# A transformer layer with product-key experts on eight cores: half gathers ahead of the full choice, three gate units moved to VectorE, split norms, tile one-hots moved from GpSimd to VectorE

## The chip, the cores and the metric

The kernel is written for one Trainium2 chip and runs as one program on all 8 of its cores. Each core owns 64 of the 512 latent tokens and computes everything that they need; the cores don't talk to each other. The metric is the device time of the slowest core in microseconds (us); of several runs the median is given.

## The reference: what is computed

One layer with d_model 2048, all in float32. A vector c gives, through SiLU and a matrix w_ada, six modulation vectors (shift, scale, gate of each half; "ada1" below is the first two, "gt2" the last gate).

```python
h = _modulate(_rms(x, g_pre_mix), sh1, sc1)
qa, ka, va, cq, ckv, kpe, ga, gb = _split_in(h @ w_in)
y  = sigmoid(ga) * (natten(qa, ka, va) @ w_branch_a) + sigmoid(gb) * (latent(cq, ckv, kpe) @ w_branch_b)
x  = x + gt1 * _rms(y @ w_out, g_post_mix)
h2 = _modulate(_rms(x, g_pre_ffn), sh2, sc2)
# PEER: 8 heads, two sets of 128 keys each, the best 16 of 256 pairs by head -> 128 experts a token of 16384
idx, gate = top_k_of_pairs(h2 @ w_query, subkeys)
act = gelu(einsum('td,thkd->thk', h2, peer_u[idx]))
x  = x + gt2 * _rms(einsum('thk,thkd->td', gate * act, peer_v[idx]), g_post_ffn)
```

## The kernel before, in words

**Weights.** All weights pass through one ring in SBUF of 16384 float32 columns (eight slots of 1 MiB, `M.w`). `UNITS` (lines 68 to 97) is the list of units in the order in which SP loads them (line 317); `ring_places` gives each its columns and the units of TensorE and of VectorE that must be done before it may be overwritten, and SP waits for these in order. Most units are 1 MiB. TensorE takes its units in the same order, and owns the order of the whole first part: keys (`ka`), own queries (`qa`), values (`va`, `cq`), branch gates, neighbourhood attention (8 head pairs, with gates 8 to 23 between them), latent attention (4 head pairs over 7 turns, with `ML_UNITS` between them), branch projections `wa` and `wb`, output projection `wo` (16 units), expert query `wq` (16 units) and the last units of the last gate, `gt2`.

**Fillers.** 48 units of w_ada (`ADA2`) and the first `GT2_DVE` = 8 of the 16 last-gate units are not multiplied on TensorE. VectorE adds them, scaled by SiLU(c), into `M.acc` (`fill`, line 677), one operation of 128x2048 each. They are strewn through `UNITS` by `fillers(n)`, and VectorE does them at fixed points of its own program (`fill_before`). In the latent attention `ML_FILLERS` says how many come in each turn; VectorE adds a turn's fillers at the end of that turn. The other `GT2_UNITS` = 8 last-gate units are loaded after wq and multiplied by TensorE (line 1422).

**Norms.** The first norm after wo: ScalarE squares the whole 128x1024 row (line 560), TensorE adds the two halves (`square_sum`, 1155), ScalarE takes the root (562), VectorE the reciprocal (826), and then scales and adds in two passes (829, 831); the same pattern gives h2 (564 to 566, 834 to 838) and ends the kernel (648, 650, 1015 to 1020), where SP stores `out` in one piece (319).

**The choice.** Queries and key scores come in two halves j (four heads each): eight wq units, copy (577), transpose, scores, copy (582), then on VectorE two rounds of MAX8, FIND_INDEX8 and MATCH_REPLACE8 and the picking of indices (852 to 893). After both halves `sel_i` is transposed by TensorE (1436), copied to `idx` (899, partition = choice of a head, column = token) and GpSimd may gather.

**Expert rows.** GpSimd gathers, for each of 64 tokens t, the 128 rows of `peer_u` that it chose into one of `SLOTS` = 14 slots of 1 MiB (line 331; gather t + 14 waits for token t's products). The slots lie on memory that other things used: seven are free once the choice is made (`N_EARLY` = 7), the other seven are ring slots, free after the last gt2 unit. TensorE spreads h2 over the partitions (1446), VectorE multiplies and sums two halves a token (988).

**Value rows once per expert.** Experts chosen by more than one token are fetched once: one-hots of each token's expert numbers (`column_one_hots` on GpSimd, 349; `row_one_hots` on VectorE, 930) give, through TensorE, a rank for each distinct expert. From token 18 on each pair of tokens b (b = 0 to 31) looks its places up: TensorE (1491), ScalarE reads them (604, `look_ok`), GpSimd makes two one-hots a token (`slot_one_hots`: `slot_q` 128x128, line 359; `slot_a` 128x64, line 360), ScalarE scales them (613, 623), TensorE adds (1500, 1510). At t = 53 VectorE makes the list `v_idx` (`value_rows`, 961 to 968), and GpSimd gathers `peer_v` by it; TensorE adds the value rows (1455), 64 tiles.

Of the kernel before, what the change touches and what calls it, by code (L numbers as in the profile page):

```python
# [27 lines left out]
P = 128  # L28
# [21 lines left out]
GT2_DVE = 8  # L50
# [23 lines left out]
UNITS += fillers(3) + [("ckv", 6)] + fillers(3) + [("ckv", 7)] + fillers(4) + [("kpe", 0)]  # L74
# [13 lines left out]
ML_FILLERS = (2, 2, 2, 2, 1, FILL, 0)  # L88
# [39 lines left out]
SLOTS = 14  # L128
GROUP = 4
# [19 lines left out]
def build(nc, a):  # L149
# [60 lines left out]
    late_at = region(sel_at, ("sel_i", [P, MPAIRS, 16], F32), ("sel_g", [P, MPAIRS, 16], F32), ("idx", [P, OWN], U32),  # L210
# [1462 lines left out]
```

## Time and profile before

| | |
|---|---|
| median of 3 runs | 1120.54 us (1117.09 to 1209.88) |
| the profiled execution | 1108.27 us |
| its span on the slowest core, core 2 | 1106.4 us (all cores 1098.9 to 1106.4) |
| core 0 in the same execution | span 1105.0 us |
| busy on core 2: TensorE, VectorE, ScalarE, GpSimd | 914.4, 446.5, 200.6, 243.1 us |
| DMA of core 2 | 358.45 MB, mean 324 GB/s |

The span runs from the first to the last instruction of one core in one profiled execution; the time of that execution is a little longer. PE is TensorE, PEld its weight load, DVE VectorE, ACT ScalarE, POOL GpSimd, SPq the queue of SyncE. In brackets behind an instruction stands how long its engine was idle before it and what ended that.

### The profile page before, as it was taken

The numbers are of one execution on the slowest core, as the hardware profiler recorded it, in microseconds if no ns is written. First come the engines' busy times: TensorE is split into PE (matmuls) and PEld (weight loads), VectorE is DVE, ScalarE is ACT, GpSimd is POOL, SyncE is SP. The second block draws the span as 40 slices with busy tenths as digits, with TensorE's granted clock in tenths as the row PEclk, the third lists the DMA queues.
The fourth block names the chain that finished last, engine by engine and source line by source line (L and its number), as shares of the span: only waits on it lengthen the run. The fifth ranks groups of instructions, "written<-read, shape, count | busy, mean of one in ns | idle before, by whom it ended". The sixth has DMA issues, their size and how long they took to land.

```text
span 1106.4 us, 11581 instructions; the slowest of 8 cores (1098.9 to 1106.4 us)
## 1 busy us (share of the span) xinstructions
PE 914.4 (83%) x4398; PEld 452.0 (41%) x4398; DVE 446.5 (40%) x790; ACT 200.6 (18%) x645; POOL 243.1 (22%) x327
## 2 busy tenths in 40 slices
PE   0489999899899999999999765764578776899976
PEld 0134444454344444445575212213335654445432
DVE  3720067554233210222442001565998777900000
ACT  4211112110000000321111002021117876100000
POOL 2000000000000000000000000018968998445520
PEclk9879999999999999999999998985889999689999
DMA  8999999999998999899979999989999999999995
GB/s 264 347 337 339 337 335 339 338 333 334 345 328 287 336 307 319 270 345 342 325 255 342 344 341 335 341 287 324 339 345 324 339 341 334 307 329 340 342 326 214
DMA packets 55527, 358.45 MB, mean 324 GB/s; under 512 B 8920, under 2 KB 9960, under 8 KB 15336
## 3 DMA queue, kind: packets, MB, share of 16 engines
q1 hardware_dynamic: 34416, 236.49, 63.1%
q0 software_dynamic: 18464, 115.97, 31.0%
q10 hardware_dynamic: 2592, 5.25, 1.4%
q8 instruction: 35, 0.57, 0.2%
q14 instruction: 20, 0.16, 0.0%
HBM read 375.44 MB, written 0.52 MB: 340 GB/s over the span
## 4 chain that ended last, share of the span: by engine, by line
PE 47%; DMA 24%; POOL 12%; DVE 9%; issue 6%; ACT 1%; SPq 1%; POOLq 0%; ACTq 0%; DVEq 0%
PE ps L1035 10%; PE ps L1165 8%; POOL slot L331 7%; PE ps L1123 6%; DMA slot<-peer_v,v_idx 5%; PE ps L1076 5%; DMA w<-ka 5%; DVE slot L988 4%; DMA w<-wo 4%; POOL slot_q L359 3%; DMA x_rest<-x_restT 2%; POOL slot_a L360 2%; PE ps L1292 2%; PE ps L1322 2%; DMA w<-wq 2%
## 5 line engine op out<-in xcount | busy, mean ns | idle before, releaser
L331 POOL DMA_INDIRECT slot<-peer_u,idx x64 | 67.1, 1049 | 756.4 <-DVE idx L899 733.5
L677 DVE SCALAR_TENSOR_TENSOR acc<-w,c,acc 128x2048 f32<-128x2048 f32 x56 | 131.6, 2350 | 138.0 <-DMA w<-fill 136.8
L988 DVE SCALAR_TENSOR_TENSOR slot<-slot,ps 128x1024 f32<-128x1024 f32 x128 | 151.2, 1217 | 26.9 <-PE ps L1446 26.4
L1455 PE MATMUL ps<-slot,wz 128*64 128x512 f32 x512 | 116.5, 610 | 10.4 <-DMA slot<-peer_v,v_idx 9.7
L1446 PE MATMUL ps<-h_parts,halves_r 128*128 128x512 f32 x256 | 96.7, 491 | 21.5 <-DVE slot L988 17.4
L1123 PE MATMUL ps<-x_kv,w 128*128 128x448 f32 x256 | 99.6, 548 | 8.7 <-DMA w<-ka 8.7
L1455 PEld LDWEIGHTS ps<-slot,wz 128*64 128x64 f32 x512 | 57.6, 224 | 68.7 <-issue 46.4
L1165 PE MATMUL ps<-w,x_kv 128*128 128x512 f32 x192 | 84.4, 596 | 0.0
L1035 PE MATMUL ps<-w,h_own 128*64 128x512 f32 (+1 forms) x384 | 83.8, 579 | 0.0
L331 POOL DMA_INDIRECT slot<-peer_v,v_idx x64 | 63.7, 995 | 65.1 <-PE ps L1455 37.1
L1123 PEld LDWEIGHTS ps<-x_kv,w 128*128 128x128 f32 x256 | 48.7, 192 | 59.2 <-issue 46.5
L1446 PEld LDWEIGHTS ps<-h_parts,halves_r 128*128 128x128 f32 x256 | 47.7, 221 | 46.0 <-DVE slot L988 37.5
L1165 PEld LDWEIGHTS ps<-w,x_kv 128*128 128x128 f32 x192 | 35.8, 190 | 46.7 <-issue 45.9
L1015 DVE RECIPROCAL rs<-root 128x1 f32<-128x1 f32 x1 | 0.2, 165 | 131.4 <-ACT root L650 131.4
L1035 PE MATMUL ps<-w,yT 128*64 128x512 f32 x128 | 31.0, 604 | 18.5 <-DMA w<-wo 18.5
L1035 PEld LDWEIGHTS ps<-w,h_own 128*64 128x64 f32 x384 | 26.1, 137 | 49.1 <-issue 48.0
L1076 PE MATMUL ps<-w,x_kv 128*128 128x512 f32 x96 | 45.2, 607 | 0.9 <-DMA w<-ckv 0.9
L604 ACT ACTIVATE spare<-ps,minus 128x128 f32<-128x128 f32 x128 | 44.8, 362 | 1.9 <-PE ps L1492 1.8
L1048 PE MATMUL ps<-w,csilu 128*32 128x256 f32 x512 | 36.5, 436 | 8.9 <-DMA w<-ada 8.8
L359 POOL TENSOR_SCALAR slot_q<-place_c,ab 128x128 f32<-128x128 f32 x64 | 39.0, 610 | 1.3
L1500 PE MATMUL ps<-slot_a,slot_q 128*128 128x128 f32 x128 | 22.4, 298 | 18.0 <-ACT slot_a L613 17.7
L1035 PE MATMUL ps<-w,h2T 128*64 128x512 f32 x128 | 30.3, 621 | 4.6 <-DMA w<-wq 4.6
(294 smaller groups left out, 1069.2 us busy)
## 6 DMA issues: line engine op xcount, KB each, us to landing
w<-fill SPq DMA_DIRECT2D x56, 1024.0 KB, 14.3
w<-ada SPq DMA_DIRECT2D x32, 1024.0 KB, 21.0
w<-gate SPq DMA_DIRECT2D x32, 1024.0 KB, 11.7
w<-wo SPq DMA_DIRECT2D x16, 1024.0 KB, 22.5
w<-wq SPq DMA_DIRECT2D x16, 1024.0 KB, 21.5
w<-ka SPq DMA_DIRECT2D x8, 1024.0 KB, 15.1
w<-qa SPq DMA_DIRECT2D x8, 1024.0 KB, 15.1
w<-va SPq DMA_DIRECT2D x8, 1024.0 KB, 11.5
```

The lines of the kernel that those rows point to most:

```text
L331: pool.indirect_dma_start(slot[n % SLOTS][:, :], None, a[src], bass.IndirectOffsetOnAxis(ap=rows, axis=0), bounds_check=last_row, oob_is_e ...
L359: pool.tensor_scalar(M.slot_q[:, i, :], M.place_c[:, 0:P], M.ab[:, t, 1:2], None, ALU.is_equal)
L604: last = act.activation(M.spare[:, i, :], ps[:, b % 2, P * i:P * i + P], ACT.Relu, bias=M.minus[:, 0:1], accum_out=M.ab[:, 2 * b + i // 2, ...
L677: dve.scalar_tensor_tensor(M.acc[:, section, :], M.w[:, PLACE[n]:PLACE[n] + SIZE["fill"]], M.c1[:, k:k + 1], M.acc[:, section, :], ALU.mul ...
L988: dve.scalar_tensor_tensor(rows, rows, 1.0, psf[:, 512 * b:512 * b + 1024], ALU.mult, ALU.mult, accum_out=M.dots[:, t, j:j + 1]).then_inc( ...
L1035: t = pe.matmul(ps[half(h), bank, 0:width], xT[:, k0 + k, :], w[:, k, h, :], start=first and k == 0, stop=last and k == n - 1)
L1048: t = pe.matmul(ps[32 * q:32 * q + 32, 7, 0:256], M.csilu[:, 2 * k:2 * k + 32], w[:, kk, 256 * q:256 * q + 256], start=(k == 0), stop=(k = ...
L1076: pe.matmul(ps[:, c, :], whole_chunk(c, k), w[:, i, :], start=(k == 0), stop=(k == KD - 1))
L1123: t = pe.matmul(ps[:, K_BANKS[b % 2], 0:NKV], w[:, k, :], M.x_kv[:, k, :], start=(k == 0), stop=(k == KD - 1))
L1165: pe.matmul(ps[:, 1 + c, :], M.x_kv[:, k, P * c:P * c + P], w[:, k - k0, :], start=(k == 0), stop=(k == KD - 1))
L1446: last = pe.matmul(ps[:, 4 + 2 * (n % BC_SLOTS) + h, :], M.halves_r[:, t:t + 1].to_broadcast([P, P]), M.h2_parts[:, 2 * j + h, :], start=T ...
L1455: last = pe.matmul(ps[half(h), j, :], M.wz[:, :, TILES[n]], slot[(OWN + n) % SLOTS][:, at:at + 512], start=(n == 0), stop=(n == OWN - 1))
```

## The change

- `GT2_DVE` goes from 8 to 11, so `GT2_UNITS` from 8 to 5: three of the last-gate units become fillers. The fillers are strewn anew: one fewer before kpe, one fewer before each of ka 5, 6 and 7; one more before va 1 and va 3; two before va 7; in the latent attention 3, 3, 3, 3 in place of 2, 2, 2, 2, 1.
- The choice of the first four heads is transposed and copied by itself, while the other four are still chosen. GpSimd then gathers the first four heads' rows (64 partitions) of tokens 0 to 5 (`HALF_FIRST` = 6). When the whole choice is there, a second gather for each of these tokens brings the other 64 rows; its index column has `ABSENT` for the first 64, whose rows are left out. The slots are ordered anew: ten are free before the last gt2 unit, four after it.
- The norms square in two halves, load the root's table ahead, multiply by the gain before the root is there, and join the scaling with the addition. The output is stored in two halves.
- The one-hots `slot_a` move from GpSimd to VectorE (`tile_one_hots`), with a semaphore of their own.

```diff
-GT2_DVE = 8
+GT2_DVE = 11
-UNITS += fillers(3) + [("ckv", 6)] + fillers(3) + [("ckv", 7)] + fillers(4) + [("kpe", 0)]
+UNITS += fillers(3) + [("ckv", 6)] + fillers(3) + [("ckv", 7)] + fillers(3) + [("kpe", 0)]
 for i in range(3):
-    UNITS += fillers(3) + [("ka", 5 + i), ("qa", 2 * i + 2), ("qa", 2 * i + 3)]
+    UNITS += fillers(2) + [("ka", 5 + i), ("qa", 2 * i + 2), ("qa", 2 * i + 3)]
 for i in range(4):
-    UNITS += fillers(2) + [("va", i), ("cq", 2 * i), ("cq", 2 * i + 1)]
+    UNITS += fillers(2 + i % 2) + [("va", i), ("cq", 2 * i), ("cq", 2 * i + 1)]
-UNITS += fillers(1) + [("va", 6), ("qb", 4), ("qb", 5), ("gate", 4), ("gate", 5)] + [("va", 7), ("gate", 6), ("gate", 7)]
+UNITS += fillers(1) + [("va", 6), ("qb", 4), ("qb", 5), ("gate", 4), ("gate", 5)] + fillers(2) + [("va", 7), ("gate", 6), ("gate", 7)]
-ML_FILLERS = (2, 2, 2, 2, 1, FILL, 0)
+ML_FILLERS = (3, 3, 3, 3, FILL, 0, 0)
+HALF_FIRST = 3 + 8 - GT2_UNITS
...
+    def rows_landed(n):
+        return 16 * (n // SLOTS + 1) + 16 * (n % SLOTS < HALF_FIRST)
...
             pool.wait_ge(idx_ok, 1)
-            for t in range(N_EARLY):
+            for t in range(HALF_FIRST):
+                gather(t, "peer_u", M.idx[half(0), t:t + 1], half(0))
+            pool.wait_ge(idx_ok, 3)
+            for t in range(HALF_FIRST):
+                pool.wait_ge(row_ld[t], 16)
+                gather(t, "peer_u", M.idx_b[:, t:t + 1])
+            for t in range(HALF_FIRST, N_EARLY):
                 gather_u(t)
...
 # slot_one_hots on GpSimd
-                    pool.tensor_scalar(M.slot_q[:, i, :], M.place_c[:, 0:P], M.ab[:, t, 1:2], None, ALU.is_equal)
-                    last = pool.tensor_scalar(M.slot_a[:, i, 0, :], M.place_c[:, P:P + OWN], M.ab[:, t, 0:1], None, ALU.is_equal)
+                    last = pool.tensor_scalar(M.slot_q[:, i, :], M.place_c[:, 0:P], M.ab[:, t, 1:2], None, ALU.is_equal)
...
 # ScalarE, first norm
-            act.wait_ge(unit_done, done("wo", 15))
-            act.activation(M.zn[:, :, :], ps[:, 2:4, :], ACT.Square, accum_out=M.ss[:, 1:2]).then_inc(row_sq, 1)
+            act.activation(M.root[:, 5:6], M.eps[:, 0:1], ACT.Sqrt)
+            for j in range(2):
+                act.wait_ge(unit_done, done("wo", 8 * j + 7))
+                act.activation(M.h2[:, j, :], ps[:, 2 + j, :], ACT.Square, accum_out=M.ss[:, 1 + 3 * j:2 + 3 * j]).then_inc(row_sq, 1)
...
 # ScalarE, last norm
-            act.wait_ge(pv_ok, OWN)
-            act.activation(M.zn[:, :, :], ps[:, 0:2, :], ACT.Square, accum_out=M.ss[:, 3:4]).then_inc(row_sq, 1)
+            act.activation(M.root[:, 4:5], M.eps[:, 0:1], ACT.Sqrt)
+            for j in range(2):
+                act.wait_ge(pv_ok, OWN + j)
+                act.activation(M.h2[:, j, :], ps[:, j, :], ACT.Square, accum_out=M.ss[:, 3 + 2 * j:4 + 2 * j]).then_inc(row_sq, 1)
...
 # VectorE, first norm
-            dve.scalar_tensor_tensor(M.zn[:, :, :], ps[:, 2:4, :], M.rs[:, 1:2], M.g1[:, :, :], ALU.mult, ALU.mult).then_inc(zn_ok, 1)
-            dve.wait_ge(zn_ok, 1)
-            dve.tensor_tensor(M.x1[:, :, :], M.xo[:, :, :], M.zn[:, :, :], ALU.add).then_inc(x1_ok, 1)
+            for j in range(2):
+                dve.wait_ge(row_sq, j + 1)
+                dve.tensor_tensor(M.zn[:, j, :], ps[:, 2 + j, :], M.g1[:, j, :], ALU.mult).then_inc(zn_ok, 1)
+            dve.scalar_tensor_tensor(M.x1[:, :, :], M.zn[:, :, :], M.rs[:, 1:2], M.xo[:, :, :], ALU.mult, ALU.add).then_inc(x1_ok, 1)
+            dve.tensor_tensor(M.h2[:, :, :], M.x1[:, :, :], M.scale2[:, :, :], ALU.mult).then_inc(h2n_ok, 1)
...
-            dve.scalar_tensor_tensor(M.h2[:, :, :], M.x1[:, :, :], M.rs[:, 2:3], M.scale2[:, :, :], ALU.mult, ALU.mult).then_inc(h2n_ok, 1)
-            dve.tensor_tensor(M.h2[:, :, :], M.h2[:, :, :], M.shift2[:, :, :], ALU.add).then_inc(h2_ok, 1)
+            dve.scalar_tensor_tensor(M.h2[:, :, :], M.h2[:, :, :], M.rs[:, 2:3], M.shift2[:, :, :], ALU.mult, ALU.add).then_inc(h2_ok, 1)
...
 # VectorE, the choice
+            def choice_copied(out, j, ok):
+                for i in range(2):
+                    picks = slice(64 * j + 32 * i, 64 * j + 32 * i + 32)
+                    last = dve.tensor_copy(out[picks, :], ps[picks, 6 + i, 0:OWN])
+                last.then_inc(ok, 1)
             for j in range(2):
+                if j:
+                    dve.wait_ge(sel_t, 1)
+                    dve.memset(M.idx_b[half(0), :], ABSENT)
+                    choice_copied(M.idx, 0, idx_ok)
                 dve.wait_ge(sc_ok, j + 1)
...
-            dve.sem_inc(sel_ok, 1)
-            dve.wait_ge(sel_t, 1)
+                dve.sem_inc(sel_ok, 1)
+            dve.wait_ge(sel_t, 2)
+            choice_copied(M.idx, 1, idx_ok)
+            dve.wait_ge(idx_ok, 2)
+            dve.tensor_copy(M.idx_b[half(1), :], M.idx[half(1), 0:HALF_FIRST]).then_inc(idx_ok, 1)
...
 # VectorE, lookups
+            def tile_one_hots(b):
+                dve.wait_ge(look_ok, b + 1)
+                if b >= TWO_RING:
+                    dve.wait_ge(w_mm, b - TWO_RING + 1)
+                for t in (2 * b, 2 * b + 1):
+                    last = dve.tensor_scalar(M.slot_a[:, t % (2 * TWO_RING), 0, :], M.place_c[:, P:P + OWN], M.ab[:, t, 0:1], None, ALU.is_equal)
+                last.then_inc(slot_oh_a, 1)
...
                 place_chain(t)
+                if 0 <= t - LOOK_AT - 2 < PAIR_LOOKUPS:
+                    tile_one_hots(t - LOOK_AT - 2)
...
 # VectorE, last norm
-            dve.scalar_tensor_tensor(M.zn[:, :, :], ps[:, 0:2, :], M.rs[:, 3:4], M.gate2[:, :, :], ALU.mult, ALU.mult).then_inc(f_n, 1)
-            dve.tensor_tensor(M.out[:, :, :], M.x1[:, :, :], M.zn[:, :, :], ALU.add).then_inc(out_ok, 1)
+            for j in range(2):
+                dve.wait_ge(row_sq, 4 + j)
+                dve.tensor_tensor(M.zn[:, j, :], ps[:, j, :], M.gate2[:, j, :], ALU.mult).then_inc(f_n, 1)
...
+            for j in range(2):
+                dve.scalar_tensor_tensor(M.out[:, j, :], M.zn[:, j, :], M.rs[:, 3:4], M.x1[:, j, :], ALU.mult, ALU.add).then_inc(out_ok, 1)
...
 # TensorE: behind the transposes of q_sb of the second half
                 transposed(M.q_sb, j, 2 + j, pq_t)
+                if j:
+                    choice_transposed(M.sel_i, (0,), 1)
                 pe.wait_ge(qT_ok, j + 1)
```

## Rows read from the trace of the kernel before

**Rows 1.** The page's slices: DMA share in tenths, 40 slices of the span.
```profile
DMA  8999999999998999899979999989999999999995
```

**Rows 2.** Stretches: start:end length, busy PE PEld DVE ACT POOL, clock, DMA share, GB/s.
```profile
164.00:300.00 136.00, 125.87 (x397) 59.76 (x398) 71.30 (x36) 14.67 (x30) 0.00 (x0) 0.99 0.99 338
300.00:500.00 200.00, 198.53 (x801) 86.68 (x800) 47.47 (x64) 23.31 (x55) 0.00 (x0) 1.00 0.94 314
...
440.00:450.00 10.00, 10.00 (x60) 4.54 (x58) 0.00 (x0) 2.99 (x5) 0.00 (x0) 1.00 0.36 111
500.00:603.00 103.00, 101.75 (x584) 64.05 (x585) 35.57 (x39) 14.38 (x22) 0.00 (x0) 1.00 0.91 314
...
603.00:720.00 117.00, 81.93 (x366) 26.29 (x364) 24.93 (x73) 8.69 (x19) 0.00 (x0) 0.96 1.00 340
740.00:750.00 10.00, 6.19 (x28) 1.86 (x28) 6.64 (x28) 0.00 (x0) 6.06 (x6) 0.67 0.53 182
...
940.00:950.00 10.00, 7.17 (x22) 4.40 (x23) 9.74 (x25) 1.03 (x5) 5.09 (x6) 0.81 0.75 289
1094.00:1106.00 12.00, 3.96 (x18) 1.59 (x14) 2.67 (x3) 2.66 (x4) 0.00 (x0) 0.88 0.13 55
```

**Rows 3.** The chain between 160 and 300 us: start, length, what.
```profile
244.37 14.95 DMA w<-ka
...
276.34 19.90 DMA w<-ka
```

**Rows 4.** Timeline of SP and of VectorE in the latent attention: start, length, instruction, idle before.
```profile
555.22 0.33 SPq L317 DMA_DIRECT2D w<-fill  x1
...
550.34 4.80 DVE L677 SCALAR_TENSOR_TENSOR acc<-w,c,acc 128x2048 f32<-128x2048 f32 x2
556.77 0.96 DVE L787 TENSOR_REDUCE nraw<-ps 128x1 f32<-128x768 f32 x1 [1.63 <-PE ps L1293]
```

**Rows 5.** From the last wq unit to the first gather: chain row, then timeline rows.
```profile
699.15 20.27 DMA w<-wq
...
725.37 0.87 DVE L852 MAX8 topv<-sc 128x8 f32<-128x128 f32 x4 [7.46 <-ACT sc L582]
...
742.37 1.06 POOL L331 DMA_INDIRECT slot<-peer_u,idx  x1 [733.55 <-DVE idx L899]
```

**Rows 6.** A stretch as in rows 2, then timeline rows: gathers 1, 14 and 24.
```profile
745.00:746.00 1.00, 0.09 (x4) 0.00 (x0) 0.81 (x3) 0.00 (x0) 0.97 (x1) 1.00 0.62 123
...
743.73 0.99 POOL L331 DMA_INDIRECT slot<-peer_u,idx  x1 [0.30 <-issue]
...
774.81 1.07 POOL L331 DMA_INDIRECT slot<-peer_u,idx  x1 [0.16 <-issue]
...
812.25 1.06 POOL L331 DMA_INDIRECT slot<-peer_u,idx  x1 [0.16 <-issue]
```

**Rows 7.** The lookups: a stretch, then groups by line (xcount | busy us, mean ns | idle before).
```profile
840.00:930.00 90.00, 68.54 (x527) 53.10 (x526) 71.65 (x141) 68.21 (x335) 84.49 (x137) 1.00 0.99 335
...
L988 DVE SCALAR_TENSOR_TENSOR slot<-slot,ps 128x1024 f32<-128x1024 f32 x128 | 151.2, 1217 | 26.9 <-PE ps L1446 26.4
...
L360 POOL TENSOR_SCALAR slot_a<-place_c,ab 128x64 f32<-128x64 f32 x64 | 28.3, 442 | 0.0
...
L930 DVE TENSOR_SCALAR oh<-place_c,e 128x128 bf16<-128x128 f32 x64 | 17.7, 378 | 0.7 <-PE ps L1468 0.7
```

**Rows 8.** Timeline of GpSimd: the last key gather and the first value gather.
```profile
933.18 1.07 POOL L331 DMA_INDIRECT slot<-peer_u,idx  x1 [0.16 <-issue]
...
943.39 1.07 POOL L331 DMA_INDIRECT slot<-peer_v,v_idx  x1 [5.07 <-DVE v_idx L968]
```

**Rows 9.** Timeline of the last norm.
```profile
1097.93 1.02 ACT L648 ACTIVATE zn<-ps 128x1024 f32<-128x1024 f32 x1 [126.33 <-PE ps L1455]
...
1099.07 1.28 ACT L650 ACT_TABLE_LOAD   x1
...
1102.17 1.23 DVE L1020 TENSOR_TENSOR out<-x,zn 128x1024 f32<-128x1024 f32 x1
```

More of the change, by code:

```diff
@@ L216, in build @@
     n_late = (ckv_at - acc_at) // 8192
-    slots_at = [acc_at + 8192 * i for i in range(n_late)] + [ckv_at + 8192 * i for i in range(3)] + [ring + 8192 * i for i in range(7)]
+    gate_units_at = [4 * PLACE[AT["gt2", i]] for i in range(GT2_UNITS)]
+    free_at = [8192 * i for i in range(8) if 8192 * i not in gate_units_at]
+    assert n_late == 4 and len(free_at) == 8 - GT2_UNITS
+    slots_at = [acc_at + 8192 * i for i in range(3)] + [ring + at for at in free_at]
+    assert len(slots_at) == HALF_FIRST
+    slots_at += [acc_at + 3 * 8192] + [ckv_at + 8192 * i for i in range(3)]
+    N_EARLY = len(slots_at)
+    slots_at += [ring + at for at in gate_units_at[:-1]]
     assert len(slots_at) == SLOTS
-    N_EARLY = n_late + 3
     for i in range(SLOTS):
@@ L895, in _ @@
                 after()
-            dve.sem_inc(sel_ok, 1)
-            dve.wait_ge(sel_t, 1)
-            for i in range(2):
-                last = dve.tensor_copy(M.idx[half(i), :], ps[half(i), 6 + i, 0:OWN])
-            last.then_inc(idx_ok, 1)
-            dve.wait_ge(idx_ok, 1)
+                dve.sem_inc(sel_ok, 1)
[3 more added lines that the diff above has]
+            dve.tensor_copy(M.idx_b[half(1), :], M.idx[half(1), 0:HALF_FIRST]).then_inc(idx_ok, 1)
             dve.tensor_scalar(M.e12_u[:, 0, :], M.idx[:, :], 7, None, ALU.logical_shift_right).then_inc(expert_ok, 1)
@@ L915, in _ @@
                               ).then_inc(sel_ok, 1)
-            dve.wait_ge(sel_t, 2)
-            for i in range(2):
-                last = dve.tensor_copy(M.gateT[half(i), :], ps[half(i), 6 + i, 0:OWN])
-            last.then_inc(gateT_ok, 1)
+            dve.wait_ge(sel_t, 3)
+            for j in range(2):
+                choice_copied(M.gateT, j, gateT_ok)
             for q in range(4):
@@ L1012, in _ @@
             weigh(OWN // BATCH - 1)
+            dve.wait_ge(gate2_ok, 2)
+            for j in range(2):
+                dve.wait_ge(row_sq, 4 + j)
+                dve.tensor_tensor(M.zn[:, j, :], ps[:, j, :], M.gate2[:, j, :], ALU.mult).then_inc(f_n, 1)
             dve.wait_ge(root_ok, 4)
@@ L1151, in gate_unit, with square_sum @@
                 rows(GATE_BANKS[b], "gate", i, M.h_own, 2 * (i % 8), i % 8 == 0, i % 8 == 7)
-            def square_sum(col, bank):
-                pe.matmul(ps[:, bank, 0:1], M.halves[:, :], M.ss[:, col:col + 1], start=True, stop=True).then_inc(ssum_mm, 1)
+            def square_sum(cols, bank):
+                for n, col in enumerate(cols):
+                    last = pe.matmul(ps[:, bank, 0:1], M.halves[:, :], M.ss[:, col:col + 1], start=n == 0, stop=n == len(cols) - 1)
+                last.then_inc(ssum_mm, 1)
             def v_unit(n):
@@ L1395, in h2_on_both_halves, with choice_transposed @@
                     pe.matmul(ps[:, WIDE_BANKS[q], :], M.halves[h, :], M.h2[h, q // 2, :], start=True, stop=True).then_inc(h2_wide, 1)
+            def choice_transposed(sel, js, n):
+                pe.wait_ge(sel_ok, n)
+                for j in js:
+                    for i in range(2):
+                        t = pe.matmul(ps[64 * j + 32 * i:64 * j + 32 * i + 32, 6 + i, 0:OWN], sel[half(i), 2 * j:2 * j + 2, :].rearrange("p c e -> p (c e)"),
+                                      M.ident[half(i), half(i)], start=True, stop=True)
+                t.then_inc(sel_t, 1)
             pe.wait_ge(subk_ld, 16)
@@ L1427, in _ @@
                 gt2_unit(i)
[L1428 to L1438 removed]
+            choice_transposed(M.sel_i, (1,), 2)
+            gt2_unit(GT2_UNITS - 2)
+            gt2_unit(GT2_UNITS - 1)
+            pe.wait_ge(idx_ok, 2)
+            choice_transposed(M.sel_g, (0, 1), 3)
             def spread(t, j):
@@ L1546, in _ @@
                 add_rows(n)
[L1547 to L1548 removed]
+            pe.wait_ge(row_sq, 5)
+            square_sum((3, 5), 2)
 def row_form(x):
```

82 lines of the change are left out of this document (37 added, 45 removed).

## The prediction

> **What bounds the kernel now.** I read the slices first, then stretches, then the chain. The slices show a DMA busy almost from end to end [rows 1]. A stretch in which TensorE waits for data moves 340 GB/s at share 1.00 (603 to 720 us) [rows 2], so a tile of 1 MiB (1.0486 MB) costs 3.08 us, be it a weight unit or one token's gathered rows. The kernel is bound by its bytes, and by the places where the DMA rests. Its share is 0.94 over 300 to 500 (12 us of rest, 6.4 of them in 440 to 450), 0.91 over 500 to 603 (9 us, nearly all between 550 and 580), 0.53 at 740 (4.7 us), 0.75 at 940 (2.5 us), and from 1094 on almost nothing moves [rows 2]. The change moves no fewer bytes. It can win only at those places, so each part is priced by the rest that it removes.
>
> **Part 1, fillers.** Three last-gate units become fillers. Up to the last wq unit the stream grows by 3 MB, 3 x 3.08 = +9.2 us if the DMA never rests. Against that stand two gains.
> (a) Four fillers fewer come before ka 7 (one before kpe, one each before ka 5 to 7), so the DMA can land it 12.3 us earlier. TensorE waited for data there: 136.0 - 125.9 = 10.1 us idle between 164 and 300 [rows 2], and the chain passes two long landings of ka [rows 3]. Stepping through: kpe gives 1.4 us; ka 1 comes 3.1 earlier and TensorE follows it; ka 5, 6 and 7 come 6.2, 9.2 and 12.3 earlier and find TensorE still busy. Some 1.8 of the 10.1 remain, at ka 1, so TensorE reaches the values 8.3 us earlier. From 300 to 500 it is busy 198.5 of 200 us [rows 2], so this carries on. The fillers come back where the DMA rested: one more before va 1 and va 3, two before va 7. Up to gate 7 the byte count is the old one.
> (b) In the latent attention twelve fillers go where nine went. The rest there comes from slots that hold fillers VectorE has not yet added: SP's next filler goes out at 555.22, right behind the pair that starts at 550.34 and takes 4.80 [rows 4]. Three take 7.2, and VectorE has 1.6 us before its next maximum in that turn [rows 4], so this slips by 0.8 and TensorE, some 0.4 from needing it, by 0.3 or 0.4. Ten units instead of eight stand ahead of the first that waits for such a filler, 31 us of work for the DMA. So 9.2 us of new bytes fill some 9 us of rest: cost +0.4 with the slip.
> Sum: the last wq lands 8.3 - 0.4 = 7.9 us earlier. Bounds: all rest ahead of it used (22 us) is 12.8 earlier; none used is 9.2 later.
>
> **Part 2, first norm.** Half squares, an early table load and a product ahead of the root cut about 3.5 us from its chain. At the end this gives 0: the DMA share is 1.00 from 603 to 720 [rows 2], and the choice waits for the last wq, landing at 719.42 [rows 5]. Without that cover it would give its 3.5.
>
> **Part 3, the choice.** From that landing to the first gather is 742.37 - 719.42 = 22.95 us [rows 5]. Added on it are the small copy into idx_b and a wait, together 0.4. The first half's transpose sits in TensorE's wait for qT, its copies and the memset in VectorE's 7.46 us wait for the scores [rows 5]: 0. The first half can't be read sooner, for its transpose stands behind the last wq and q_sb. So six half gathers (3 MB) go out some 5 us after the landing and share the DMA with 5 gate units: 8 MB, as the 8 gate units were. The DMA runs dry at the same distance from wq as now, just as the whole choice comes.
>
> **Part 4, key rows.** Call the first gather after the whole choice T. Data flows from T + 2.9 (share 0.62 in 745 to 746, its first busy us) [rows 6]. GpSimd's order after T: before, 7 gathers, 16 one-hots, 7 gathers, 8 one-hots, then gather 14 at T + 32.4; after, 10 gathers, the same one-hots, 4 gathers, so again T + 32.4. Three gathers at 1.30 us each [rows 6] put the first one-hots 3.9 us later, which holds tokens 1 and 2; token 3 waits for a later group whose time is unchanged. Of 14 tiles 3 MB are there already, so the DMA is through at T + 2.9 + 11 x 3.08 = T + 36.8 instead of T + 46.1. But gathers 14 to 24 leave (812.25 - 774.81) / 10 = 3.74 us apart [rows 6], slower than 3.08. Gather 24 leaves at T + 69.9 and lands at T + 75.9 at best; before it landed by 2.9 + 25 x 3.08 = T + 80.0. So 4.1 of 9.2 us are kept, the rest becomes rest between gathers 17 and 24. Bounds 0 and 9.2; I take 4.1, as it follows from issue times.
>
> **Part 5, tile one-hots.** From 840 to 930 GpSimd is busy 84.5 of 90 us [rows 7]; with 3.31 us a token it loses two of 442 ns [rows 7] and comes to 2.4. VectorE is busy 71.7 of 90, 2.63 a token, and gains two operations of 128x64. No row has one on VectorE; the nearest is 128x128 at 378 ns [rows 7]. By size I take half, 0.2 each (0.1 to 0.4): 2.63 + 0.4 = 3.03 (2.8 to 3.4). ScalarE and TensorE are busy 68 of 90 [rows 7], 2.5 a token. All lie under 3.08, so the DMA sets the pace with a queue ahead of it, as now (share 0.99) [rows 7]: the stage itself gains 0. What it buys comes later: the last key gather leaves at 933.18 and the first value gather at 943.39, after a wait for the list [rows 8], and the DMA rests 2.5 us. After, the list is ready while a queue of over 10 us stands, and TensorE starts on value rows earlier, where the DMA rested 0.6 at 980. Gain 2.9; bounds 0 and 2.9.
>
> **Part 6, last norm.** From the last product at 1097.93 to the end of the span are 8.5 us: Square 1.02 and its read, table load 1.28, root, reciprocal, two VectorE passes of which the last takes 1.23, and a store of 3.0 [rows 9]. After: half a Square and read 0.8, sum and root 0.8, reciprocal 0.2, two halves of 0.65, the store 2.9: 6.0. Gain 2.5 (2.0 to 3.2).
>
> **Sum**, against the profiled execution, 1108.3 us (span 1106.4 and 1.9 around it): -7.9 + 0.4 - 4.1 - 2.9 - 2.5 = -17.0. Core 0, nearly as long, rests less at 940; for it I take 1 us off: -16.0, so 1092.3. The median of the runs shown, 1120.5, is 1.011 times the profiled one: 1092.3 x 1.011 = 1104.3. Times below are on that scale. A measurement of this kernel tells about 2%, 22 us, from no change.
>
> **Rivals.**
> A, the fillers still hold their slots: three a turn hold more than two, the DMA rests at 550 to 580 as now, and the 9.2 us come on top. For it: fillers 53 to 55 can't start before 550 either. Against it: the ten units of Part 1. -16 + 8.9 = -7, 1113.
> B, the half gathers give nothing. For it: what is left after T lies all on the second half of the partitions, and if each half has DMA engines of its own, those of the second have as much to do after T as before. Part 4 gives 0: -12, 1108. Against it: the 5 us of rest between gathers 17 and 24 let the loaded half catch up. The Trainium skill's page "DMA: Bandwidth & Descriptors", section "The descriptor swizzle", states such a split for a 128-partition transfer, eight engines for each 64 partitions. No row here shows single engines; by that rule alone the time would be B's.
> C, all rest is used: 12.8 at wq and 9.2 at the key rows, with 2.9 and 2.5: -27, 1093. For it: nothing but bytes is left to bound it. Against it: GpSimd's 3.74.
> D, slower: VectorE takes GpSimd's place. Its new one-hots stand behind a wait for ScalarE's place readings; behind them in its order wait the next token's products, behind these TensorE's spreads, and the gathers wait for the slots. With p us a token the queue of some 9 us before the DMA at token 35 is used up: 29 x (p - 3.08) - 9 of rest, and the list comes 4p + 1 after the last key gather, whose rows cover 3.08: 33p - 100.4 in all. That outweighs the 16.0 us of the sum from p = 3.53; at 3.8 it is 25 us of rest, +9 in the end, 1130. For it: VectorE's products already wait 26.4 us for TensorE [rows 7]. Against it: a token of slack in the order of the loops.
>
> **How the numbers follow.** Forecast 0.53, A 0.15, B 0.10, C 0.15, D 0.07. The forecast's own range is 1097 to 1110. C and the forecast's lower edge lie over 2% (below 1098): faster 0.20. D passes 2% only from p = 4.2: slower 0.03. The rest, 0.77, is within. The range 1089 to 1122 leaves out most of D and the lower edge of C.
>
> **What would show it.** Right: a DMA share near 1 in 440 to 450 and 550 to 580; the last wq landing near 711.5; half gathers from about 717, the rest near 735; a share of 0.8 to 0.9 some 45 to 70 us later; GpSimd well under 94% and tokens 3.0 to 3.1 us apart in the lookups; no rest at the list; 6 us from last product to end. Wrong: rest left at 550 to 580 (A), the last key row no earlier against T (B), gathers 14 to 24 without rest (C), VectorE over 95% or its one-hots waiting, at more than 3.3 us a token (D).

## The result, and the profile after

The changed kernel took 1111.9 us, the median of seven runs (1106.6 to 1132.6), beside 1120.5 for the kernel before on the same chip: ratio 0.9935, interval 0.9912 to 0.9958, some 7.3 us faster. In some executions one die of the chip runs longer at a lower clock; the ratio leaves these out, so it isn't the quotient of the two medians. Forecast were 1104.3 us and 16 us. So the sign and "within 2%" came true, and more than half of the gain is missing.

The stretches of core 2, against [rows 2]:

```profile
164.00:300.00 136.00, 131.70 (x418) 62.80 (x417) 64.56 (x34) 14.66 (x30) 0.00 (x0) 1.00 1.00 331
300.00:500.00 200.00, 194.07 (x793) 84.84 (x791) 54.87 (x69) 24.51 (x57) 0.00 (x0) 0.99 0.99 323
440.00:450.00 10.00, 10.00 (x64) 4.41 (x64) 0.99 (x2) 4.83 (x7) 0.00 (x0) 1.00 0.98 320
500.00:603.00 103.00, 101.23 (x567) 62.89 (x568) 42.17 (x40) 13.28 (x19) 0.00 (x0) 0.98 0.99 331
603.00:720.00 117.00, 80.96 (x360) 25.65 (x356) 25.09 (x74) 9.16 (x22) 0.00 (x0) 0.97 1.00 337
735.00:760.00 25.00, 6.54 (x32) 1.77 (x32) 18.10 (x63) 0.65 (x3) 9.14 (x9) 0.55 0.86 211
...
840.00:930.00 90.00, 78.24 (x584) 55.99 (x581) 87.65 (x223) 74.65 (x379) 70.81 (x95) 1.00 0.99 331
...
940.00:950.00 10.00, 8.23 (x25) 4.89 (x24) 9.32 (x21) 2.05 (x7) 6.91 (x7) 0.72 0.99 330
```

The rest is gone just where the prediction said: share 0.98 in 440 to 450 (0.36 before), 0.99 in 500 to 603 (0.91), 0.99 in 940 to 950, the place of the wait for the list (0.75). Yet the copy of q_sb that follows the last wq unit starts at 722.9, mean of the eight cores, where before it started at 718.0: 5 us later, not 7.9 earlier. These two profiles are no clean pair: the profiled execution of before took 1108.3 us, 9 us less than the shortest other run of that kernel here (1117.1). The third number to see is the rate: 331 GB/s at share 1.00 in 164 to 300 where before moved 338. And from 735 to 760 only 211 GB/s move, at share 0.86.

GpSimd's timeline from the first half gather on, against [rows 5, 6]:

```profile
728.46 1.00 POOL L343 DMA_INDIRECT slot<-peer_u,idx  x1 [719.62 <-DVE idx L893]
...
734.69 1.37 POOL L343 DMA_INDIRECT slot<-peer_u,idx  x1 [0.30 <-issue]
746.64 1.00 POOL L343 DMA_INDIRECT slot<-peer_u,idx_b  x1 [10.57 <-DVE idx_b L935]
747.95 0.99 POOL L343 DMA_INDIRECT slot<-peer_u,idx_b  x1 [0.30 <-issue]
751.07 0.99 POOL L343 DMA_INDIRECT slot<-peer_u,idx_b  x1 [2.13 <-DMA slot<-peer_u,idx]
753.21 0.99 POOL L343 DMA_INDIRECT slot<-peer_u,idx_b  x1 [1.14 <-DMA slot<-peer_u,idx]
754.98 0.99 POOL L343 DMA_INDIRECT slot<-peer_u,idx_b  x1 [0.79 <-DMA slot<-peer_u,idx]
...
782.17 1.06 POOL L343 DMA_INDIRECT slot<-peer_u,idx  x1 [0.16 <-issue]
```

T is 746.64. Three second halves wait for the landing of first halves (2.13, 1.14 and 0.79 us), so gather 14 leaves at T + 35.5, forecast T + 32.4. Short stretches of the same time:

```profile
748.00:751.00 3.00, 0.98 (x8) 0.10 (x8) 0.00 (x0) 0.00 (x0) 0.94 (x1) 0.50 0.95 191
...
754.00:757.00 3.00, 1.04 (x3) 0.88 (x4) 2.97 (x10) 0.00 (x0) 1.91 (x3) 0.50 0.55 216
757.00:760.00 3.00, 1.01 (x3) 0.29 (x1) 2.97 (x12) 0.00 (x0) 2.38 (x3) 0.50 0.52 213
760.00:763.00 3.00, 0.00 (x0) 0.00 (x0) 1.52 (x4) 0.00 (x0) 2.29 (x3) 0.50 0.96 339
```

Up to 751 the first halves are on their way: nearly all engines are busy, and only 191 GB/s move. From 754 the second halves are: half of the engines busy, 213 GB/s. With whole rows, at 760, it is 339.

The groups of the lookups, against [rows 7], and the timeline of the end, against [rows 9]:

```profile
L1030 DVE SCALAR_TENSOR_TENSOR slot<-slot,ps 128x1024 f32<-128x1024 f32 x128 | 150.9, 1215 | 10.6 <-PE ps L1500 10.4
...
L997 DVE TENSOR_SCALAR slot_a<-place_c,ab 128x64 f32<-128x64 f32 x64 | 13.3, 274 | 0.0
```

```profile
1098.53 2.02 PE L1509 MATMUL ps<-slot,wz 128*64 128x512 f32 x8 [0.46 <-DMA slot<-peer_v,v_idx]
...
1099.74 0.60 ACT L669 ACTIVATE h<-ps 128x512 f32<-128x512 f32 x1 [131.75 <-PE ps L1509]
...
1102.47 1.42 DVE L1067 SCALAR_TENSOR_TENSOR out<-zn,rs,x 128x512 f32<-128x512 f32 x2
1103.25 1.01 SPq L331 DMA_DIRECT2D out<-out  x2
```

A tile one-hot takes 274 ns on VectorE (forecast 200), GpSimd falls from 84.5 to 70.8 us of the 90, VectorE rises to 87.7. That is 97% of the stretch, and over 95% was to be a sign of rival D. But the gathers of 31 tokens leave in 87.4 us, 2.8 us a token:

```profile
839.05 0.99 POOL L343 DMA_INDIRECT slot<-peer_u,idx  x1 [1.49 <-DVE slot L1030]
...
926.47 1.05 POOL L343 DMA_INDIRECT slot<-peer_u,idx  x1 [0.38 <-issue]
```

The forecast was 3.0 to 3.1, D wanted over 3.3, before had 3.31. TensorE's last product ends at 1100.55, the span at 1106.4: 5.9 us, forecast 6.0, before 8.5.

### The profile page after: what moved, and what is told of

Same layout as the page of the kernel before. It is cut to its first block, busy times and chain, and to the rows that moved or that the text cites. A ratio compares the mean times of both kernels' runs of the same rounds, so it can differ in the third digit from the quotient of the medians.

```text
span 1108.6 us, 11655 instructions; the slowest of 8 cores (1099.4 to 1108.6 us)
## 1 busy us (share of the span) xinstructions
PE 923.4 (83%) x4386; PEld 451.8 (41%) x4386; DVE 462.2 (42%) x866; ACT 199.8 (18%) x651; POOL 220.6 (20%) x269
## 4 chain that ended last, share of the span: by engine, by line
PE 45%; DMA 30%; DVE 14%; issue 5%; POOL 4%; ACT 1%; SPq 1%; DVEq 0%; POOLq 0%; ACTq 0%
PE ps L1082 9%; DVE slot L1030 8%; PE ps L1170 8%; DMA slot<-peer_v,v_idx 8%; PE ps L1214 6%; DMA w<-wo 4%; DMA w<-ckv 3%; DMA w<-va 3%; PE ps L1123 3%; POOL slot L343 3%; DMA x_rest<-x_restT 2%; PE ps L1500 2%; DMA slot<-peer_u,idx 2%; DMA w<-kpe 2%; DMA w<-ada 2%
## 5 line engine op out<-in xcount | busy, mean ns | idle before, releaser
L698 DVE SCALAR_TENSOR_TENSOR acc<-w,c,acc 128x2048 f32<-128x2048 f32 x59 | 138.7, 2350 | 155.9 <-DMA w<-fill 154.2
L1030 DVE SCALAR_TENSOR_TENSOR slot<-slot,ps 128x1024 f32<-128x1024 f32 x128 | 150.9, 1216 | 10.1 <-PE ps L1500 9.8
L1509 PE MATMUL ps<-slot,wz 128*64 128x512 f32 x512 | 119.5, 616 | 17.1 <-DMA slot<-peer_v,v_idx 16.3
L1500 PE MATMUL ps<-h_parts,halves_r 128*128 128x512 f32 x256 | 103.2, 505 | 26.8 <-DVE slot L1030 22.1
```

The lines of the kernel that those rows point to most:

```text
L698: dve.scalar_tensor_tensor(M.acc[:, section, :], M.w[:, PLACE[n]:PLACE[n] + SIZE["fill"]], M.c1[:, k:k + 1], M.acc[:, section, :], ALU.mul ...
L1030: dve.scalar_tensor_tensor(rows, rows, 1.0, psf[:, 512 * b:512 * b + 1024], ALU.mult, ALU.mult, accum_out=M.dots[:, t, j:j + 1]).then_inc( ...
L1500: last = pe.matmul(ps[:, 4 + 2 * (n % BC_SLOTS) + h, :], M.halves_r[:, t:t + 1].to_broadcast([P, P]), M.h2_parts[:, 2 * j + h, :], start=T ...
L1509: last = pe.matmul(ps[half(h), j, :], M.wz[:, :, TILES[n]], slot[(OWN + n) % SLOTS][:, at:at + 512], start=(n == 0), stop=(n == OWN - 1))
```

## The experiments

They ran on five more chips, named II to VI here, and times are told as ratios to the kernel before on the same chip. Two things in the rows tell the chips apart: the rate in 0 to 120 us, where all these kernels (but the two with an added load) run the same program, and TensorE's mean granted clock in 164 to 440 on core 2 (on VI without the added load).

```
chip             I (result)  II         III      IV         V          VI
runs             -           e1-e4      e5-e7    e8-e11     e12-15     e16-18
GB/s, 0-120 us   317-321     321-326    322-328  315-322    319-326    322-328
clock, 164-440   0.99        0.89-0.90  0.99-1   0.88-0.90  0.98-0.99  1.00
before, us       1120.5      1135.5     1107.1   1139.7     1110.4     1108.2
changed kernel   0.9935      0.9942              1.0018     0.9909
no halves                    0.9976              1.0039
all ports                               0.9874   0.9994     0.9879     0.9873
old fillers                                      0.9970     0.9959
```

Intervals are 0.0016 to 0.0035 to either side.

**The same two kernels on one chip.** No edit.

> The kernel before, run again for its profile on the chip of the runs beside it. In 0 to 164 us its program and that of the changed kernel are the same, yet the changed kernel's profile shows 318 and 334 GB/s in 0 to 120 and 120 to 164 us, where before had 322 and 339 at the same share of 1.00. If that difference is one of chip or run, this profile and those of the runs beside it agree there within 1 GB/s. If it stays beside them, something in the program sets it. Time 1117 to 1121 us.

> The changed kernel on the same chip: ratio 0.9935 to the kernel before, within 0.002 of it, and about 250, 210 and 210 GB/s in the 25 us in which the half gathers run.

Both programs move 321 to 326 GB/s in 0 to 120 us, 323 in the mean of the cores: the lower rate there in the profile of the changed kernel belonged to its chip (or run), not to the program. In 164 to 300 a part of the difference does go with the program: on chip V, at share 1.00, the changed kernel moves 333 GB/s and the old order of fillers 337 (means of eight cores), where the two profiles of the result have 330 and 338. The profiled execution of the kernel before took 1139.7 us here, expected 1117 to 1121; the ratio of the changed one is 0.9942. New is the clock. Stretches of core 2, first of the changed kernel on chip II, then the same kernel on chip V:

```profile
200.00:290.00 90.00, 90.00 (x223) 43.33 (x223) 34.31 (x18) 6.65 (x10) 0.00 (x0) 0.81 0.83 272
```

```profile
200.00:290.00 90.00, 90.00 (x271) 43.59 (x271) 38.63 (x19) 6.66 (x10) 0.00 (x0) 0.98 0.98 330
```

TensorE is busy 90 of 90 us in both. At clock 0.81 it gets through 223 matmuls and not 271 (0.82 of them), and the DMA waits for it, share 0.83. Both kernels had such a stretch on chip II, some 160 us long and beginning between 150 and 290 us by core; TensorE had been busy 43.5 of the 44 us from 120 to 164.

**Whole gathers alone.**

```diff
-            for t in range(HALF_FIRST):
-                gather(t, "peer_u", M.idx[half(0), t:t + 1], half(0))
-            pool.wait_ge(idx_ok, 3)
-            for t in range(HALF_FIRST):
-                pool.wait_ge(row_ld[t], 16)
-                gather(t, "peer_u", M.idx_b[:, t:t + 1])
-            for t in range(HALF_FIRST, N_EARLY):
+            pool.wait_ge(idx_ok, 2)
+            for t in range(N_EARLY):
                 gather_u(t)
...
```

> The changed kernel with whole gathers alone: the ten of them after the whole choice, none before. Theory 1 (half gathers load half of the DMA's engines, and pay nothing or less): the rate between the last wq unit and 25 us after T stays above 300 GB/s wherever the DMA has work, gather 14 leaves at T + 32.4 and not T + 35.5, and the time is 0 to 3 us shorter than the changed kernel's. Rival (the prediction's: the halves give 4.1 us): 4 us longer than the changed kernel.

0.9976 against 0.9942: by the times the halves are worth 3.8 us here, and 2.4 on chip IV (1.0039 against 1.0018), but the intervals overlap in both pairs. The traces are sharper: from the last copy of the choice to the last output, mean of eight cores, the halves save 1.8 us here (358.1 to 356.3) and 1.5 on chip IV (362.1 to 360.6). So my theory that they pay nothing fell, and they pay about half of the prediction's 4.1. They do so although they are slow; the DMA without them, core 2:

```profile
750.00:762.00 12.00, 1.70 (x16) 0.29 (x12) 10.99 (x39) 0.65 (x3) 0.00 (x0) 0.64 0.05 19
...
765.00:786.00 21.00, 7.63 (x49) 5.42 (x47) 14.62 (x41) 1.85 (x4) 18.27 (x26) 0.55 0.96 321
```

**Second halves as 64 rows.** Their indices go to partitions 0 to 63 by two more transposes.

```diff
-            pool.wait_ge(idx_ok, 3)
+            pool.wait_ge(idx_ok, 2)
             for t in range(HALF_FIRST):
-                pool.wait_ge(row_ld[t], 16)
-                gather(t, "peer_u", M.idx_b[:, t:t + 1])
+                gather(t, "peer_u", M.idx_b[half(0), t:t + 1], half(1))
...
```

> The changed kernel with the second half gathers as gathers of 64 rows into partitions 64 to 127, with their indices in partitions 0 to 63, instead of gathers of 128 rows of which 64 lie out of bounds. They also don't wait for the first halves. If a gather's engines follow from the number of its row among the rows of the gather, the rate after T is that of whole gathers, above 300 GB/s, and up to 4 us come free. If they follow from the partition that is written, the rate stays near 215 GB/s and only the waits go: the time is 0 to 1 us shorter.

```profile
750.00:786.00 36.00, 12.85 (x76) 6.39 (x76) 25.92 (x83) 4.50 (x9) 22.02 (x29) 0.57 1.02 218
```

All engines are busy for 36 us and 218 GB/s move. Ratio 0.9972 (0.9939 to 1.0005), beside 0.9942 no gain from the waits that went. So it is not the number of engines: eight bring 213 GB/s to 64 neighbouring partitions, sixteen bring 218. That points at the partitions that are written, and the next kernel tries it. The Trainium skill's page "SBUF — State Buffer", section "Door 1: The DMA port swizzle (why `[64,N]` ≈ `[32,N]`)", says that partitions 0 to 63 reach 8 of 16 ports, at 27.2 GB/s a port some 218 GB/s. By that rule the two runs agree, and by the formula there partitions 0 to 31 together with 64 to 95 reach all sixteen.

**All ports.** The two choices are laid over the partitions in quarters, and each is fetched by 128-row gathers with the other's rows out of bounds.

```diff
-                    picks = slice(64 * j + 32 * i, 64 * j + 32 * i + 32)
+                    picks = slice(64 * i + 32 * j, 64 * i + 32 * j + 32)
...
-                gather(t, "peer_u", M.idx[half(0), t:t + 1], half(0))
+                gather(t, "peer_u", M.idx_a[:, t:t + 1])
...
```

> The changed kernel with the first choice's rows in partitions 0 to 31 and 64 to 95 (in place of 0 to 63) and the second's in 32 to 63 and 96 to 127, both fetched by gathers of 128 rows of which 64 lie out of bounds. Theory (64 neighbouring partitions take no more than some 210 GB/s, whichever engines bring them): a first half gather now takes 1.5 us and not 2.5, the rate after them stays above 300 GB/s wherever the share is 1.00, no stretch shows share 0.53, and the time is 0 to 4 us shorter than the changed kernel's (0.990 to 0.994 to the kernel before); the 5.5 us that the halves cost in rate were partly caught up later. Rival (a gather with rows out of bounds is slow by itself): still some 210 GB/s, and the same time.

> 2 to 5 us faster than the changed kernel on the same chip, whatever the chip's kind: its halves move at the full rate. At the full clock and 337 GB/s 0.9874 again.

0.9874 on chip III, below the 0.990 to 0.994 that I had expected, and 0.9879 (0.9849 to 0.9909) on chip V. The changed kernel's 0.9909 there has an overlapping interval, but all four runs with all ports (1095.1 to 1098.7 us) lie under its three (1100.6 to 1101.1). Core 2 there, the changed kernel first, then all ports:

```profile
730.00:735.00 5.00, 0.82 (x8) 0.29 (x12) 4.30 (x8) 0.21 (x2) 0.00 (x0) 0.50 1.01 193
...
745.00:750.00 5.00, 2.04 (x4) 1.16 (x4) 4.94 (x20) 0.00 (x0) 3.88 (x4) 0.50 0.62 226
```

```profile
730.00:735.00 5.00, 0.51 (x8) 0.29 (x12) 4.24 (x9) 0.53 (x3) 0.00 (x0) 0.50 0.90 310
...
745.00:750.00 5.00, 0.00 (x0) 0.00 (x0) 2.98 (x8) 0.00 (x0) 3.96 (x5) 0.50 0.98 287
```

At share 1.01 the first halves moved 193 GB/s, with all ports 310 at 0.90; the second 226 at 0.62, with all ports 287 at 0.98, whole rows among them in both. The gathers with all ports have 64 of their 128 rows out of bounds too, so that isn't what makes the halves slow. The landings no longer hold GpSimd; core 0 on chip III, T and gather 14, 32.4 us apart as the prediction had it:

```profile
734.09 0.99 POOL L343 DMA_INDIRECT slot<-peer_u,idx_b  x1 [10.08 <-DVE idx_b L900]
...
766.49 1.07 POOL L343 DMA_INDIRECT slot<-peer_u,idx  x1 [0.16 <-issue]
```

From the last copy of the choice to the last output, mean of eight cores, chip V took 358.8 us with whole gathers (old fillers), 356.7 with the change's halves, 353.6 with all ports. Six half gathers give 2.1 us as they are and 5.2 over all ports; against whole gathers with the new fillers all ports give 5.5 on chip III and 6.7 on IV. What is missing of the 9.2 us that were there early shows between gathers 17 and 24. Core 2 on chip V, whole gathers, then all ports:

```profile
790.00:820.00 30.00, 21.72 (x95) 10.98 (x93) 29.75 (x68) 4.29 (x10) 24.26 (x33) 0.73 1.00 342
```

```profile
790.00:820.00 30.00, 18.96 (x87) 9.13 (x85) 29.68 (x69) 3.80 (x9) 22.33 (x30) 0.86 0.96 290
```

The eight cores move 341 GB/s here with whole gathers and 301 with all ports, at shares of 0.92 to 0.98: some 3.5 us of the 30 (an estimate, 1 - 301/341).

**Part 1 on several chips.** Old fillers: GT2_DVE = 8 and the order of fillers of before, with whole gathers; the norms and one-hots of the change stay.

> Whole gathers alone, and the kernel before's eight last-gate units on TensorE with its order of fillers: what is left of the change are both norms and the tile one-hots. The prediction's prices (2.9 for the one-hots, 2.5 for the last norm) make 5.4 us less than before, ratio 0.995, and by its Part 1 (fillers 7.9 us) the same kernel with the new fillers, at 0.9976, would have to be 8 us faster than this one. Theory now (TensorE bounds 160 to 500 us wherever its granted clock is 0.81, so moving fillers away from there frees nothing, and 3 MB are added): this one is at 0.995 and so 2 to 5 us faster than that with the new fillers. Rival (the norms and one-hots give nothing): ratio 1.000, and the new fillers give 3 us.

> Whole gathers alone, eleven units on VectorE as in the changed kernel, but the four fillers that it took from ahead of kpe and ka 5 to 7 are back there, and gone from ahead of va 1, va 3 and va 7; the twelve in the latent attention stay. By the prediction's Part 1 (a) this gives up 8 us against the same kernel with the new order. Theory now: where TensorE's clock is 0.81 in 160 to 320 us, the DMA rests there (share 0.87), the four fillers cost nothing there and fill that rest: 0 to 6 us faster than the new order at 0.9976, and va 7 is issued sooner against ka 7. With the clock at 1.00 throughout they cost up to 8.

The second kernel puts four fillers back (whole gathers too):

```diff
-UNITS += fillers(3) + [("ckv", 6)] + fillers(3) + [("ckv", 7)] + fillers(3) + [("kpe", 0)]
+UNITS += fillers(3) + [("ckv", 6)] + fillers(3) + [("ckv", 7)] + fillers(4) + [("kpe", 0)]
...
-    UNITS += fillers(2) + [("ka", 5 + i), ("qa", 2 * i + 2), ("qa", 2 * i + 3)]
+    UNITS += fillers(3) + [("ka", 5 + i), ("qa", 2 * i + 2), ("qa", 2 * i + 3)]
...
```

Old fillers gave no ratio on this chip; its lowest time was 1102.8 us, that of the kernel before 1105.3. The fillers back at ka gave 0.9985 (0.9975 to 0.9995). My theory had them free, with a clock of 0.81 in mind; this chip was at 1.00, and they cost 9.2 us at the copy of q_sb (721.0 against 711.8, means of eight cores). That is the prediction's (a). The next chip was the opposite:

> The changed kernel, beside the three variants on one chip. Both earlier measurements of it are 0.9935 and 0.9942. Theory (its halves move at half rate because 64 neighbouring partitions take only some 210 GB/s): it is 5 us or more slower than the variant with all ports (0.9874 on another chip), and within 2 us of the one without halves; what it lost of its 3 MB ahead it paid in rate. Rival (the chips differ, not the kernels): all ports and this one agree within 2 us.

> Halves over all ports: ratio 0.9874 again within 0.003, 5 to 8 us faster than the changed kernel. Rival: the same as the changed kernel, 0.993 to 0.994. If TensorE's clock is at 0.81 in 160 to 320 us on this chip, both ratios lie some 0.005 higher, and their distance stays.

> Whole gathers alone. With the clock at 1.00 in 160 to 500 us, Part 1's 6 to 8 us are there and the ratio is 0.989 to 0.992; all ports gains the forecast 4 us on it. With the clock at 0.81 in that stretch 0.9976, as before. Its DMA rests some 12 us between the last gate unit and the whole choice.

> Whole gathers and the old fillers: norms and one-hots alone. 0.995 to 0.997 by the sum of Parts 5 and 6 (5.4 us) and the one fast run of before (1102.8 against 1106). Against the kernel with the new fillers it shows Part 1: 4 to 8 us slower with the clock at 1.00, 0 to 3 us faster with the clock at 0.81 in 160 to 320 us.

Most of this missed. The changed kernel gains nothing (1.0018), all ports is at 0.9994 and not at 0.9874, 2.7 us faster than the changed kernel and not 5, and whole gathers with the new fillers stand 7.8 us behind the same with the old ones (1.0039 against 0.9970). The copy of q_sb starts at 751.4, 746.5 and 748.7 with the new fillers, at 743.4 with the old. Core 2 of the changed kernel, then of old fillers:

```profile
300.00:400.00 100.00, 100.00 (x316) 42.91 (x312) 28.21 (x12) 4.96 (x9) 0.00 (x0) 0.89 0.94 301
```

```profile
300.00:400.00 100.00, 99.33 (x315) 42.68 (x314) 28.07 (x12) 5.17 (x9) 0.00 (x0) 0.89 0.93 310
```

TensorE sets the pace in both, so it reaches the values no sooner (first va issued at 303 to 304 against 305), and the 3 MB come on top. Chip V has the full clock and the higher rate again:

> The changed kernel, for the chip's kind. Theory (the rest that Part 1 removes was slack: it swallowed whatever slowed the DMA or TensorE): with some 337 GB/s at share 1.00 and the clock at 1.00 in 160 to 500 us the last wq unit lands near 712 us and the ratio is 0.988 to 0.991; with 331 GB/s and the clock at 1.00 near 725 us and 0.993 to 0.994; with the clock under 0.95 there 0.994 to 1.002. Rival (the first measurement's 0.9935 is this kernel's gain on every chip with the full clock): 0.9935 with 337 GB/s too.

> All ports with the four fillers back ahead of kpe and ka 5 to 7. With the clock at 1.00 its last wq unit lands 7 to 8 us later than that of all ports, as in the one look at it (720 to 721 us against 711 to 713). With the clock at 0.81 to 0.9 in 160 to 320 us TensorE needs the units later than the DMA brings them, and the four fillers cost nothing: the same landing within 2 us, or up to 3 earlier.

> Norms and one-hots alone: 0.9965 to 0.997 on any chip, 3.5 us less than before. Its last wq unit against that of the changed kernel is Part 1 by itself: 6 to 8 us later at 337 GB/s and full clock, the same within 2 at 331 GB/s and full clock, 4 to 8 us earlier at a lower clock.

0.9909 (0.9874 to 0.9944), 0.9944 and 0.9959. The first is in the theory's range, but its interval holds the rival's 0.9935 too: by the times chips I and V can't be told apart. Core 2's issues of the wkn units (the last ones ahead of the latent attention) and copies of q_sb, changed kernel, then old fillers:

```profile
L328 SPq DMA_DIRECT2D w<-wkn x2: 328/328/328, 469.9 to 471.6; - x2
...
L596 ACT ACTIVATE q_sb<-ps x2: 597/598/598, 690.8 to 715.3; 128x512 f32<-128x512 f32 x2
```

```profile
L328 SPq DMA_DIRECT2D w<-wkn x2: 327/328/328, 475.6 to 477.3; - x2
...
L591 ACT ACTIVATE q_sb<-ps x2: 597/597/597, 694.0 to 719.4; 128x512 f32<-128x512 f32 x2
```

Means of eight cores, old fillers against the changed kernel and all ports, whose programs agree that far: first va issued 295.2, 287.8 and 287.3; first wkn 476.2, 470.3 and 469.2; copy of q_sb 719.6, 716.5 and 714.6. Part 1 stands at 7.6, 6.5 and 4.0 us (5.8 at the last on chip III). The fillers back at ka cost 8.9 again (723.5).

**A slower DMA by hand.** Up to the last wq units, every twelfth unit is followed by a copy of 256 KB from HBM to HBM, into the output's place.

```diff
+                if n % 12 == 6 and n < AT["wq", 12]:
+                    if n > 12:
+                        sp.wait_ge(out_st, 16 * (n // 12))
+                    sp.dma_start(a["out"][:, 0, :], a["ada1"][n // 12][:, 0:512]).then_inc(out_st, 16)
...
```

> All ports once more, the mark for the two runs beside it: 0.9874 to 0.988 at full clock, the last wq unit landing 711 to 718 us.

> All ports with an added load: up to the last wq units every twelfth unit is followed by a copy of 256 KB from one place in HBM to another, 18 or 19 in all, some 1 us of the DMA each, so about 2 to 3% of its time up to there, as on a slower chip. Its DMA has no rest to give (share 0.99), so both theories expect the whole load on its path: the last wq unit 14 to 25 us later.

> Whole gathers and old fillers with the same added load. Theory (the rest that Part 1 removes was slack): its 15 to 20 us of rest ahead of the last wq unit take up a part of the load, so its last wq unit moves by 4 to 8 us less than that of all ports, from 718 to 723 us without the load, and the two land within 2 us of each other: Part 1 is worth nothing on a DMA that is 2% slower. Rival (Part 1 takes 4 to 6 us off on any chip): both move by the same, and the distance stays 4 to 6 us.

0.9873, 1.0348 (1.0323 to 1.0373) and 1.0358 (1.0333 to 1.0383). Core 2's copies of q_sb, all ports, then with the load, then old fillers with the load:

```profile
L596 ACT ACTIVATE q_sb<-ps x2: 597/597/597, 687.8 to 712.5; 128x512 f32<-128x512 f32 x2
```

```profile
L602 ACT ACTIVATE q_sb<-ps x2: 597/597/597, 741.4 to 766.7; 128x512 f32<-128x512 f32 x2
```

```profile
L597 ACT ACTIVATE q_sb<-ps x2: 597/597/597, 731.7 to 755.5; 128x512 f32<-128x512 f32 x2
```

I had expected 14 to 25 us, and the load was more than twice that: means of eight cores go from 712.8 to 765.6 with the new fillers, 52.8 us. With the old ones they go to 757.6, from 717.6 on chip III or 719.6 on chip V: 38 to 40. So 13 to 15 us of the load went into rest that only the old order has (4 to 8 were expected). The lead of the new one, 4 to 6 us, turns into a lag of 8 (a distance within 2 was expected). The whole kernels come out alike only because all ports give some 5 us back behind the choice (351.1 against 356.1 us from its last copy to the last output). The size of the load makes this stronger than a chip that is 2% slower would be; the direction is shown, not that size. That the lower granted clock (0.97 against 1.00 in 300 to 500 on core 2 of all ports) had no part in it isn't shown.

## Why the prediction was wrong in size

Two terms of the sum failed, and chip V shows them at the full clock of the first profile, where the changed kernel gains 10.1 us and not 16: Part 1 took 4.0 us off and not 7.9, Part 4 2.1 and not 4.1.

- **What bounds the kernel**: right. Bytes and rests; every part did what it did through them.
- **Part 1 (a), 8.3 us**: nearly right on a chip like that of the profile (7.6 at the values, 6.5 to 8.5 at wkn; undone it costs 9). **(b), +0.4**: mis-sized. Between wkn and the last wq unit the lead shrinks from 6.5 to 4.0, on chip III from 8.5 to 5.8: +2.5 to 2.7. I had taken the rest of core 2, 9 us in 500 to 603, while old fillers show 0.97 over 500 to 700 on most cores, 6 us. The first profile already had it: core 2 has share 0.72 in 550 to 580, the other seven cores 0.84 to 0.88.
- **Part 4, 4.1 us**: the early rows do pay, but 1.5 to 2.1 us in the traces. The step that failed is the price of their bytes, 3.08 us a MiB: the halves move at 190 to 220 GB/s. With that undone Part 4 gives 5.2 to 6.7 us, and its limit is the forecast one: the gathers still leave 3.74 us apart, and the rest came, as 301 GB/s and shares of 0.92 to 0.98 in 790 to 820 on chip V (forecast 0.8 to 0.9).
- **Parts 2, 3, 5 and 6**: forecast -5.0 together, or -5.4 without the copy into idx_b that old fillers doesn't have; measured -4.6 on V (0.9959) and -3.4 on IV. VectorE's one-hots were dearer (274 ns), and no wait came of it; the end is 5.9 us.
- **The scaling by 1.011, and with it Part 1's worth on another chip**: a step that leaves something out. I took the difference between the profiled execution and the other runs as one factor on everything. But rest is slack: where the DMA or TensorE is slower, the old order loses less than the new one, which has none. Part 1 was worth 4 to 6 us on III and V, and on IV it cost 3 to 8 at the copy of q_sb. For chip I, with full clock and 317 to 321 GB/s at the start, this may be behind a gain of 7.3 beside 10 on V, and behind the late q_sb. It isn't shown: the two gains don't differ beyond their intervals, and how the 7.3 us divide over the parts was not measured.
- **Rivals**: B gave the halves nothing, since half of the engines would have as much to do as before. The half of the engines is in the rows (share 0.52 in 757 to 760; by the rule that B took from the Trainium skill's page "DMA: Bandwidth & Descriptors", section "The descriptor swizzle", the trace agrees there), but the limit is at the partitions, and the halves still pay. A's number, 1113, was nearly the result by luck, for its reason didn't come: the rest at 550 to 580 is gone. C didn't come; of D one sign came (VectorE at 97%), its cost didn't (2.8 us a token).

On chip V the parts add up: -4.6 - 4.0 - 2.1 = -10.7, measured -10.1. Part 4's 2.1 and Part 1's 4.0 are read from the same traces as two stages of one distance, so the times test only their sum.

## What to carry to other kernels

A rest of the DMA is also a buffer: filling it gains its length only where the clock and the rate are those of the profile, so price it on all cores, and say what is left of it on a chip whose clock or rate is lower. Rows that are gathered early should be split over the partitions in quarters (0 to 31 with 64 to 95), not by halves: 287 to 310 GB/s in place of 193 to 226 here. The version with all ports is the best here with the new fillers, 0.987 to 0.988 on three chips and 0.9994 on the slowest, where the old fillers without halves stand at 0.9970, with overlapping intervals.

## What the runs showed of the hardware

- 64 neighbouring partitions take 190 to 220 GB/s, from eight engines or sixteen, where 128 take 339 and two separate quarters (0 to 31 with 64 to 95) up to 310. A share of 1.00 doesn't tell this; the GB/s beside it do.
- Chips differ by 1 to 2% in the DMA's rate for the same program in 0 to 120 us (318 to 319 GB/s in four profiles of chip IV, 325 to 326 in three of III, means of eight cores), and in the clock that TensorE gets when it is busy without a pause: 0.98 or 0.81 over 90 us.
- A copy of 256 KB from HBM to HBM delayed the last wq unit by 2.9 us (52.8 / 18) where the DMA had no rest, nearly as much as 1 MiB into the partitions (3.08).
